# An eighth raw weight slot for seven experts, and another place and moment for the fetched rows

## What was changed

Body 2 gets an eighth raw slot, laid over the rows y (at y_at), where rows_in and rows_back were. rows_in now lies in the space of ln_gb, and is fetched only when the fourth chunk of the expert has been read. The two buffers rows_back, used after expert 6, lie over y. As 42 units aren't a multiple of eight, the count of uses of each slot is kept per step, and units loaded ahead of the next body are counted as that body's.

```diff
-LO_SLOTS = (5, 5, 7, 7, 7, 7)
+LO_SLOTS = (5, 5, 8, 7, 7, 7)
...
+                    self.turn[body, step, k] = per_slot[slot]
...
     def turns(self, body, step, k):
 
-        slot = self.slot(body, 0, k)
-        assert REPEATS[body] == 1 or self.uses[body] % self.sizes[body] == 0
-        same = [i for i in range(self.uses[body]) if self.slot(body, 0, i) == slot]
-        return step * len(same) + (self.slot_base[body][slot] + same.index(k) + 1)
+        if isinstance(step, int):
+            return self.turn[body, step, k]
+        first, then = (self.turn[body, n, k] for n in range(2))
+        assert self.uses[body] % self.sizes[body] == 0
+        return step * (then - first) + first
...
-        rows_in, rows_back = (at(f"rows_{n}", y_at + D * i, [P, D]) for i, n in enumerate(("in", "back")))
+        rows_back = [at(f"rows_back{i}", y_at + D * i, [P, D]) for i in range(2)]
+        rows_in = at("rows_in", top[0], [P, D])
         ln_gb = take("ln_gb", [P, 2, 512])
...
-        raw_at += [x_t_at, x_t_at + UNIT]
+        raw_at += [x_t_at, x_t_at + UNIT, y_at]
...
-        units = Ring(LO_SLOTS, UNITS, (0, 0, 1, 1, 1, 1), spare)
+        units = Ring(LO_SLOTS, UNITS, (0, 0, 1, 0, 0, 0), spare)
...
         def unit_of(body, step, k):
 
-            return (step, k) if body < 2 or k < EXPERT_UNITS else (step + 1, k - EXPERT_UNITS)
+            if body < 2 or k < EXPERT_UNITS:
+                return body, step, k
+            if body == 3 or body == 2 and step == NE - 2:
+                return body + 1, 0, k - EXPERT_UNITS
+            return body, step + 1, k - EXPERT_UNITS
...
                 if step:
                     pool.wait_ge(t_full, tbanks.done(2, step - 1, GROUPS[2] - 1))
+                for r in out_read:
+                    pool.wait_ge(r, pairs.done(2, step, 3))
                 pool.dma_start(rows_in[:, :], table[(step + 1) * P:(step + 2) * P, :]).then_inc(s.rows_fetched.sem, 16)
...
-                pool.indirect_dma_start((rows_back, rows_in)[j % 2][:, :], None, table[:, :],
+                pool.indirect_dma_start(rows_back[j % 2][:, :], None, table[:, :],
```

More of the change, by code:

```diff
@@ L86, in __init__ @@
         self.sizes, self.uses, self.offsets, self.spare = sizes, uses, offsets, spare
-        self.base, self.lag, self.slot_base = [], [], []
+        self.base, self.lag, self.turn = [], [], {}
         last, n, per_slot = {}, 0, [0] * max(sizes)
@@ L90, in __init__ @@
             self.base.append(n)
-            self.slot_base.append(list(per_slot))
             lags = [sizes[body]] * count
@@ L511, in program @@
         s = Signals()
+        s_back = [s.back_landed0.sem, s.back_landed1.sem]
         def unit_of(body, step, k):
-            return (step, k) if body < 2 or k < EXPERT_UNITS else (step + 1, k - EXPERT_UNITS)
+            if body < 2 or k < EXPERT_UNITS:
[3 more added lines that the diff above has]
+            return body, step + 1, k - EXPERT_UNITS
         block = ctx.enter_context(nc.Block())
@@ L523, in load @@
             def load(first, step, k):
[L524 to L528, removed]
+                unit = step * UNITS[me.body] + (first + (LAYER1_ORDER, BLOCK2_ORDER, range(EXPERT_UNITS), range(EXPERT_UNITS + LAST_LEAD), range(EXPERT_UNITS + LEAD))[me.body][k])
+                body, step, k = unit_of(me.body, step, k)
+                slot = units.slot(body, step, k)
+                sp.wait_ge(w_used, units.free(body, step, k))
                 sp.dma_start(raw[slot][:, :], t["weights"][unit]).then_inc(raw_landed[slot], 16)
@@ L557, in _ @@
             last = first + UNITS[1] + (NE - 1) * UNITS[2]
-            for k in range(UNITS[3]):
+            for k in range(UNITS[3] + LAST_LEAD):
                 load(last, 0, k)
-            for k in range(LAST_LEAD):
-                load(last, 1, k)
             sp.wait_ge(s.busiest_known.sem, 1)
@@ L705, in _ @@
                     pool.wait_ge(*me.at(s.combined, j - 1))
-                pool.indirect_dma_start((rows_back, rows_in)[j % 2][:, :], None, table[:, :],
+                pool.indirect_dma_start(rows_back[j % 2][:, :], None, table[:, :],
                                         bass.IndirectOffsetOnAxis(ap=homes[:, j:j + 1], axis=0))\
-                    .then_inc((s.back_landed.sem, s.in_landed.sem)[j % 2], 16)
+                    .then_inc(s_back[j % 2], 16)
             pool.wait_ge(*me.at(s.combined, 4))
@@ L722, in high_part @@
             def high_part(body, step, k):
-                step, k = unit_of(body, step, k)
+                body, step, k = unit_of(body, step, k)
                 slot = units.slot(body, step, k)
@@ L1518, in combine @@
                 k, tt = divmod(j, TT)
-                dve.wait_ge((s.back_landed.sem, s.in_landed.sem)[j % 2], 16 * (j // 2 + 1))
+                dve.wait_ge(s_back[j % 2], 16 * (j // 2 + 1))
                 if k:
@@ L1523, in combine @@
                     dve.wait_ge(*me.at(s.acc_added, 0))
-                dve.scalar_tensor_tensor(out=acc[:, tt, :], in0=(rows_back, rows_in)[j % 2][:, :], scalar=shares[:, j:j + 1],
+                dve.scalar_tensor_tensor(out=acc[:, tt, :], in0=rows_back[j % 2][:, :], scalar=shares[:, j:j + 1],
                                          in1=acc[:, tt, :], op0=ALU.mult, op1=ALU.add).then_inc(*me.up(s.combined))
```

## The computation

```python
D_MODEL = 1024
SEQ = 256
N_EXPERTS = 8
TOP_K = 2
D_FF_EXPERT = 3584

def swiglu(x, w_gate, w_up, w_down):
    return (jax.nn.silu(x @ w_gate) * (x @ w_up)) @ w_down

def moe_swiglu(x, w_router, e_gate, e_up, e_down):
    t = x.reshape(B * S, D)
    logits = (t @ w_router).astype(jnp.float32)
    top_val, top_idx = lax.top_k(logits, TOP_K)
    top_w = jax.nn.softmax(top_val, axis=-1)
    gates = jnp.sum(jax.nn.one_hot(top_idx, N_EXPERTS) * top_w[..., None], axis=1)
    out = jnp.zeros_like(t)
    for e in range(N_EXPERTS):
        out = out + gates[:, e:e + 1] * swiglu(t, e_gate[e], e_up[e], e_down[e])
    return out.reshape(B, S, D)
```

## Where the time went without the edit

| what | before |
|---|---|
| median of three runs | 2090.98 us |
| profiled execution | 2083.31 us, span 2081.5 us |
| TensorE (PE) busy | 2035.6 us, 98% |
| VectorE (DVE) busy | 1576.3 us, 76% |
| ScalarE (ACT) busy | 1199.8 us, 58% |
| weight units loaded | 497 of 1024.0 KB, median 6.4 us from issue to landing |
| experts 0 to 7 | from about 1090 us to about 2040 us |

### Profiler output for the unedited kernel

The page is one execution under the profiler, slowest core; times in us unless marked ns, Lnnn a source line. Parts: engine busy times, 40 slices in busy tenths (PEclk is TensorE's granted clock), DMA queues, the critical chain, the costliest instruction groups (busy, mean ns, idle before and its releaser), DMA issues.

```text
span 2081.5 us, 24041 instructions
## 1 busy us (share of the span) xinstructions
PE 2035.6 (98%) x9640; PEld 1678.1 (81%) x9640; DVE 1576.3 (76%) x1553; ACT 1199.8 (58%) x1075; POOL 126.5 (6%) x134
## 2 busy tenths in 40 slices
PE   8999999999999999999999999999999999999996
PEld 6888888888888787887877878888787888878885
DVE  6687654787655676446779888888888988888897
ACT  5455443454544454434537767777777767777774
POOL 1511000500000101000001000000000000000100
PEclk9999999999999999999999999999999999999998
DMA  6446455424555445554449989898999989899994
GB/s 251 148 171 230 175 189 182 142 102 142 191 184 199 159 160 206 190 186 169 162 142 370 381 352 398 336 416 334 417 369 363 393 341 415 333 417 374 398 402 178
DMA packets 82211, 554.97 MB, mean 267 GB/s; under 512 B 9504, under 2 KB 9664, under 8 KB 18480
## 3 DMA queue, kind: packets, MB, share of 16 engines
q1 hardware_dynamic: 73952, 525.43, 66.2%
q0 software_dynamic: 8144, 27.95, 3.6%
HBM read 538.14 MB, written 15.20 MB: 266 GB/s over the span
## 4 chain that ended last, share of the span: by engine, by line
PE 86%; DVE 7%; DMA 4%; ACT 2%; issue 1%; SPq 0%; DVEq 0%; ACTq 0%
PE bank L2150 13%; PE bank L2152 13%; PE bank L2151 13%; PE bank L2753 13%; PE bank L2755 13%; PE bank L2754 13%; DMA raw<-in_weights 4%; DVE w_lo L1128 3%; PE bank L2224 2%; PE bank L2248 2%; ACT w_hi L729 1%; PE bank L2417 1%; PE bank L2389 1%; DVE x_lo L1166 1%; PE bank L2634 0%
## 5 line engine op out<-in xcount | busy, mean ns | idle before, releaser
L1128 DVE TENSOR_TENSOR w_lo<-raw,w_hi 128x2048 fp32r<-128x2048 f32 x497 | 1122.3, 2294 | 223.1 <-ACT w_hi L729 222.6
L729 ACT ACTIVATE w_hi<-raw 128x2048 fp32r<-128x2048 f32 x497 | 926.9, 1912 | 149.9 <-PE bank L2152 85.1
L2150 PE MATMUL bank<-w_hi,x_hi 128*128 128x512 f32 x944 | 376.6, 399 | 8.6 <-DVE x_lo L1261 3.8
L2152 PE MATMUL bank<-w_lo,x_hi 128*128 128x512 f32 x944 | 368.7, 391 | 0.0
L2151 PE MATMUL bank<-w_hi,x_lo 128*128 128x512 f32 x944 | 367.8, 390 | 0.0
L2753 PE MATMUL bank<-w_hi,xe_hi 128*128 128x512 f32 x896 | 354.1, 395 | 9.7 <-DVE w_lo L1128 9.7
L2755 PE MATMUL bank<-w_lo,xe_hi 128*128 128x512 f32 x896 | 349.5, 390 | 0.0
L2754 PE MATMUL bank<-w_hi,xe_lo 128*128 128x512 f32 x896 | 349.0, 389 | 0.0
L2150 PEld LDWEIGHTS bank<-w_hi,x_hi 128*128 128x128 f32 x944 | 177.4, 188 | 46.2 <-issue 7.4
L2152 PEld LDWEIGHTS bank<-w_lo,x_hi 128*128 128x128 f32 x944 | 177.2, 188 | 38.1
L2753 PEld LDWEIGHTS bank<-w_hi,xe_hi 128*128 128x128 f32 x896 | 168.3, 188 | 48.5 <-issue 9.1
(11 more groups left out here) (361 smaller groups left out, 1788.9 us busy)
## 6 DMA issues: line engine op xcount, KB each, us to landing
raw<-in_weights SPq DMA_DIRECT2D x497, 1024.0 KB, 6.4
table<-ws_t POOLq DMA_DIRECT2D x32, 256.0 KB, 2.8
rows_in<-table POOLq DMA_DIRECT2D x7, 512.0 KB, 12.5
table<-rows_out POOLq DMA_DIRECT2D x7, 512.0 KB, 9.3
raw<-in_weights SPq DMA_DIRECT2D x8, 256.0 KB, 6.8
x<-in_x SPq DMA_DIRECT2D x2, 512.0 KB, 6.6
gb<-in_ln_mix_g POOLq DMA_DIRECT2D x2, 512.0 KB, 4.0
gb<-in_ln_mix_b POOLq DMA_DIRECT2D x2, 512.0 KB, 6.2
```

Source lines behind the costliest of these rows:

```text
L729: act.activation(w_hi[splits.slot(body, step, k)][:, :], raw[slot][:, :], ACT.Copy).then_inc(*me.up(s.hi_made))
L1128: dve.tensor_tensor(w_lo[slot][:, :], raw[slot][:, :], w_hi[high][:, :].bitcast(F32), ALU.subtract)\
L2150: pe.matmul(out, hi[:, place, rows], w_hi[high][:, cols], start=first, stop=False)
L2152: mm = pe.matmul(out, hi[:, place, rows], w_lo[low][:, cols], start=False, stop=last)
```

## Measured

Run time stayed within half a per cent, down by 0.49%.

| | before | changed kernel |
|---|---|---|
| median, first comparison | 2089.93 us (2086.57 to 2093.93, 5 runs) | 2079.58 us (2077.81 to 2081.16, 5 runs) |
| ratio, 95% interval | | 0.9951 [0.9936, 0.9966] |
| median, second comparison (below) | 2086.13 us (2084.19 to 2097.07, 23 runs) | 2079.92 us (2078.39 to 2088.76, 12 runs) |
| ratio, 95% interval | | 0.9967 [0.9949, 0.9984] |
| span of the profiled execution | 2081.5 us | 2079.4 us |

The account below looks back on a forecast made before the run. It took TensorE as the bound in experts 0 to 6, with DMA close behind. At most 7.2 us from six boundaries, less at some, plus 1 to 2 us from expert 0, made about 7: 2090.98 - 7 = 2084 us, range 2078 to 2091.

Parts of the forecast that it names:

- TensorE is the bound, with small stalls at the starts of experts: Experts 0 to 6: TensorE busy for 128.14 and 129.68 of 130 us, at best 0.3 to 1.9 us idle per expert.
- The moved fetch is what gains: At the six expert boundaries: 512 KB leave the full stretch ahead of unit 7, 1.2 us each, 7.2 us at most.
- The eighth slot alone gives little: At an expert's start: unit 7 gets its slot 2.8 us earlier, but what is queued before it sets its landing.
- The unit that stalls TensorE is number 7: After an expert's start: TensorE stalls for weight unit 7, whose load takes 13.84 us.
- The uneven supply comes from the distance of five that every expert inherits: Before an expert ends: DMA busy only 0.62 of the time, as its first four units inherit expert 0's distance.
- Expert 0 may give 1 to 2 us from one more unit ahead: In expert 0, which now gets one more unit loaded ahead: a possible gain of 1 to 2 us.
- The fetch in the fourth chunk might delay weights there: Strongest way to the other side: weights delayed while DMA is full; 0.5 us per expert lost gives 2094 us.
- The size: Whole kernel: six boundaries at most 7.2 us, less where little was idle, expert 0 1 to 2 us; together about 7.

Follow-up runs that it names:

- second comparison: The full change measured beside the late fetch with seven slots, both against the kernel before: 2079.92 us, ratio 0.9967, and 2081.72 us, ratio 0.9968.

## Review

### Why the prediction was right

It forecast 2084 us (2078 to 2091) and faster. The measured medians are 2079.58 and 2079.92 us. The main cause is the moved fetch: the 512 KB of rows no longer travel among the weights that TensorE waits for just after an expert's start, and this alone gave 6.5 of the 7.04 us that the full change gained between the ends of expert 0 and expert 6. These two ends are the marks below, the moments at which ScalarE writes the last half of `rows_out` for each; between them lie six periods of one expert each.

- **TensorE is the bound, with small stalls at the starts of experts.** Right. A period without a stall takes 118.59 us, as a kernel shows whose loads are asked for in time. The kernel before took 721.64 / 6 = 120.27 us, so 10.1 us over six periods were to be had, and the change takes 7.04 of them.
- **The moved fetch is what gains, 0.524 MB at 423 GB/s = 1.2 us per boundary.** Right. The six periods before were 120.69, 119.36, 120.75, 120.80, 119.25 and 120.79 us, after 119.50, 118.60, 119.23, 119.56, 118.58 and 119.13: gains of 1.19, 0.76, 1.52, 1.24, 0.67 and 1.66 us, 1.17 us in the mean. The two small ones are those where only 0.77 and 0.66 us were lost. Two others are well above 1.2 us, so the size over the rate gives the mean and no upper bound for one boundary. With the fetch moved and only seven slots the kernel took 2082.6 us against 2087.28, and 2081.72 against 2086.13 a second time, with the marks 715.11 and 714.63 us apart. The full change beside the second of them took 2079.92 us, with the marks 714.87 us apart.
- **The eighth slot alone gives little, as the landing is set by what is ahead at full rate.** Right. With eight slots and the fetch at its old moment the kernel took 2088.57 us against 2087.28, and the load of the late unit, the weight unit for which TensorE stalls after an expert's start, lengthened to 13.90 to 16.67 us from 12.20 to 13.88. At the start of expert 3 that unit was asked for 2.72 us sooner after the mark and landed 16.46 us after it, where before it was 16.56. The DMA engines moved 410 GB/s at such a start (24 us of expert 4, before). The page "DMA: Bandwidth & Descriptors" of the Trainium skill, section "Where 436 GB/s comes from", puts the ceiling of a core's DMA ports at about 435 GB/s; the 420 to 429 GB/s that short stretches show here agree with it. The same section says that for transfers from HBM a lower limit binds, about 358 GB/s per core; the stretches of weight loads here ran above it, and the measurement decides. By the ceiling of the ports asking sooner can't make data come sooner once the engines are full, and the trace agrees. The same page, in "Queues, rings and completion order", has each DMA engine take turns between its queues, which fits row traffic of another queue delaying weights that were asked for before it; no run here shows the turns themselves.
- **The unit that stalls TensorE is number 7.** Right at the starts of experts 3, 4 and 6 only. At those of experts 1, 2 and 5 the chain passes through unit 6, whose load begins at the mark itself and not one unit of work later. This changes nothing in the sum.
- **The uneven supply comes from the distance of five that every expert inherits.** Right, and it is the root of the stall. The first four unit loads of every expert wait as if the slot had been used five units ago, although from expert 1 on it was seven. With the fetch and the seven slots left as they were and only these four waits made true, the kernel took 2078.36 us against 2087.28, and all six periods were 118.59 us within 0.01. SyncE's longest wait for a slot at the start of expert 4 was 8.3 us before, 11.0 us with the full change and 2.9 us with true distances. So the change relieves a shortage that the ring's own count creates, and the slot lengthens the pause.
- **Expert 0 may give 1 to 2 us from one more unit ahead.** Wrong, and it is the step that failed: it gave nothing. From the first `w_lo` piece of the stage to the end of expert 0 it is 121.00 us before and 121.01 us after. There was no stall for the unit to remove. In expert 0 TensorE waits once, 1.5 us for its first `w_lo`, in both kernels, and then it is busy for 110.00 of 110.00 us in both. The DMA engines did move more in the first 12 us, 326 GB/s where it was 242.
- **The fetch in the fourth chunk might delay weights there.** It didn't. TensorE is busy for 20.00 of the 20.00 us from 1640 to 1660 us, while the DMA engines stay full longer, 420 GB/s where it was 370.
- **The size.** The sum was 7 us: at most 7.2 us at the six boundaries, less what the two with little idle can't give back, and 1 to 2 us of expert 0. The boundaries gave 7.04 us in one profile and 721.64 - 714.87 = 6.8 us in another, close to the most that was allowed though two of them gave little, and expert 0 gave nothing. That the sum comes out is in part luck: the two misses cancel. The medians say 10.35 us in a comparison of five runs each and 6.21 us in one of 12 and 23 runs. The first is most likely the stall together with scatter of the rest: runs of before alone lie between 2084.19 and 2097.07 us in the second. That part was not isolated. The forecast of 2084 us is some 4 us too long because it starts from 2090.98 us, the median of three runs; 35 and 23 runs of the same kernel gave 2087.28 and 2086.13 us.

### What to carry to other kernels

Where DMA engines run at their limit just after a boundary and idle just before it, look first at what holds the requests back. Here four waits of a ring took the smallest distance over all steps, and making them true gained 10.1 us between the marks, where a slot and a moved transfer together gained 7.04. A deeper ring didn't help a load that waited in a full queue; moving other bytes out of that stretch did, by their size over the rate in the mean, and by no more than TensorE lost there. One more unit ahead gave nothing where TensorE didn't wait for loads. When a change acts in one stage, measure it between two marks in that stage: here 5 us differed elsewhere between two profiles, with a granted clock of 1.00 and 0.94 in the first 60 us.

### What the runs showed of the hardware

Two executions of the changed kernel reached the end of expert 0 at 1224.14 and at 1221.05 us, with a granted clock of 0.94 and of 0.97 over their first 60 us; the kernel before reached it at 1219.16 us with 1.00. Over whole runs it is alike: of the 23 runs of the kernel before in the second comparison, those under 2087 us have a mean granted clock of 0.994 to 0.997, and the five slowest, 2090.94 to 2097.07 us, of 0.989 to 0.992. A load of 1 MB landed after 12.20 to 16.67 us where the chain passes through it at the boundaries, while the median over the whole kernel before was 6.4 us: one and the same transfer costs about twice as much or more by where it stands. In such a full stretch an earlier request only lengthened it: asked for 2.72 us sooner, the load took 16.46 us where it had taken 13.84.
